# Delta rule of a hybrid encoder layer: the four-tap convolutions computed two tiles at a time on the four 64x64 quarters of TensorE's array

## What was changed

Two tiles, p and p+1, are convolved together. The diagonal matrices shrink to 64 columns, and each tap becomes four 64x64 matmuls over 512 columns: low rows to low columns and high rows to high columns for tile p in one bank, low to high and high to low for tile p+1 in the other bank. The host rolls the columns of w_in and the taps of every second tile by 64, so that the crossed quarters put the channels back in place. In pre blocks a pair is projected over three steps (6, then 2 and 5, then 3 matmuls) and convolved in the fourth. In own blocks each tile is still projected in one step; the pair (q, q+1) is convolved two steps after the start of q, right behind `level`, and the next projection of that (even) step moves to the step's end; the one of the odd step stays in its place. The tanh and SiLU of q stand in the step of the convolution, those of q+1 in the step behind it. Some small work of ScalarE and GpSimd changes its place too (`softplus`, `x_scale`, `u_part`).

```diff
@@ -142,7 +142,8 @@
                 SPRE = npre // 2
                 T = NTOK // 128
                 TPRE = npre * TT
-                dgw = SB(s1, "dgw", [128, 12, 4, 128], BF16)
+                dgw = SB(s1, "dgw", [128, 12, 4, 64], BF16)
+                id64 = SB(s1, "id64", [128, 64])
...
                         it = [("f", p) for p in range(8)] + [("h", 0)]
-                        at = (0, 2, 4, 6, 8, 10, 12, 14, 15, 16)
+                        at = (0, 2, 4, 6, 8, 10, 12, 13, 15)
                     else:
                         it = [("f", p) for p in range(8)]
                         at = range(0, 17, 2)
                     for i, (k_, p_) in enumerate(it):
-                        ITEMS.append((k_, s_, p_, 16 * s_ + at[i], 16 * s_ + at[i + 1]))
+                        ITEMS.append((k_, s_, p_, 16 * s_ + at[i]))
 
                 NPW, NCV, NSI, NSQ, PREV = [], [], [], [], []
-                PROJ, COPY, CONV, SILU, last = {}, {}, {}, {}, {}
-                for q, (k_, s_, p_, a0, a1) in enumerate(ITEMS):
+                PROJ, COPY, CONV, TANH, SILU, last = {}, {}, {}, {}, {}, {}
+                for q, (k_, s_, p_, a0) in enumerate(ITEMS):
                     NPW.append(sum(i[0] in "fh" for i in ITEMS[:q + 1]))
                     NCV.append(sum(i[0] == "f" for i in ITEMS[:q + 1]))
                     NSI.append(sum(i[0] in "fg" for i in ITEMS[:q + 1]))
                     NSQ.append(sum(i[0] == "f" and not 4 <= i[2] < 8 for i in ITEMS[:q + 1]))
                     PREV.append(last.get(p_) if k_ == "f" else None)
-                    for a in range(a0, a1):
-                        PROJ[a] = (q, a - a0, a1 - a0)
-                    if k_ != "g":
-                        COPY[a1 - 1] = q
                     if k_ == "f":
                         last[p_] = q
-                        CONV[a1] = q
-                    if k_ != "h":
-                        SILU[a1] = q
+                    if k_ == "h":
+                        PROJ[a0] = ((q, 0, 8),)
+                        COPY[a0] = q
+                    elif k_ == "g":
+                        PROJ[a0] = ((q, 0, 8),)
+                        TANH[a0 + 1] = SILU[a0 + 1] = SILU.get(a0 + 1, ()) + (q,)
+                    elif p_ % 2 == 0:
+                        if s_ >= SPRE:
+                            PROJ[a0], PROJ[a0 + 1] = ((q, 0, 8),), ((q + 1, 0, 8),)
+                            cv = a0 + 2
+                            COPY[a0], COPY[a0 + 1] = q, q + 1
+                            TANH[cv] = SILU[cv] = (q,)
+                        elif s_ == SPRE - 1 and p_ == 6:
+                            PROJ[a0], PROJ[a0 + 1] = ((q, 0, 8),), ((q + 1, 0, 8),)
+                            cv = a0 + 2
+                            COPY[a0], COPY[a0 + 1] = q, q + 1
+                            TANH[cv] = SILU[cv] = (q,)
+                        else:
+                            PROJ[a0] = ((q, 0, 6),)
+                            PROJ[a0 + 1] = ((q, 6, 8), (q + 1, 0, 5))
+                            PROJ[a0 + 2] = ((q + 1, 5, 8),)
+                            cv = a0 + 3
+                            COPY[a0 + 1], COPY[a0 + 2] = q, q + 1
+                            TANH[cv] = SILU[cv] = (q,)
+                        CONV[cv] = q
+                        SILU[cv + 1] = (q + 1,)
+                        if cv % 16 != 11:
+                            TANH[cv + 1] = (q + 1,)
+                        else:
+                            TANH[cv] = (q, q + 1)
...
-                    def project(q, k, w):
-                        kind, s, p, a0, a1 = ITEMS[q]
+                    def project(q, k0, k1):
+                        kind, s, p, a0 = ITEMS[q]
                         bank = ps[q % 2]
                         U = uT[s % 2]
-                        if k == 0:
+                        if k0 == 0:
                             if q == first_item(s):
                                 e.wait_ge(s_u, 4 * (s + 1))
                             if s == 0 and p == 0:
@@ -545,33 +569,39 @@
                                 else:
                                     e.wait_ge(s_si, NSI[q - 2])
                         if kind == "h":
-                            if k == 0:
-                                for i in range(4):
-                                    for kt in range(8):
-                                        m = e.matmul(bank[:, 4 * i:4 * i + 4], lhsT=Wc(kt, 1536 + 128 * i, 1664 + 128 * i), rhs=U[:, kt, 508:512],
-                                                     start=(kt == 0), stop=(kt == 7))
-                                m.then_inc(s_pj, 1)
+                            for i in range(4):
+                                for kt in range(8):
+                                    m = e.matmul(bank[:, 4 * i:4 * i + 4], lhsT=Wc(kt, 1536 + 128 * i, 1664 + 128 * i), rhs=U[:, kt, 508:512],
+                                                 start=(kt == 0), stop=(kt == 7))
+                            m.then_inc(s_pj, 1)
                             return
-                        for kt in range(8 * k // w, 8 * (k + 1) // w):
+                        for kt in range(k0, k1):
                             if kind == "g":
                                 m = e.matmul(bank[:, 0:512], lhsT=U[:, kt, p * 128:(p + 1) * 128], rhs=Wc(kt, 3072, 3584), start=(kt == 0), stop=(kt == 7))
                             else:
                                 c0 = 1536 + 128 * ftile(p)
                                 m = e.matmul(bank[:, 0:512], lhsT=Wc(kt, c0, c0 + 128), rhs=U[:, kt, :], start=(kt == 0), stop=(kt == 7))
-                        if k == w - 1:
+                        if k1 == 8:
                             m.then_inc(s_pj, 1)
 
                     def convolve(q):
-                        kind, s, p, a0, a1 = ITEMS[q]
-                        e.wait_ge(s_prw, NPW[q])
+                        kind, s, p, a0 = ITEMS[q]
+                        e.wait_ge(s_prw, NPW[q + 1])
                         if q == 0:
                             e.wait_ge(s_ms, 1)
                         if PREV[q] is None:
-                            e.wait_ge(s_dgw, p + 1)
-                        if PREV[q] is not None:
-                            e.wait_ge(s_hl, NCV[PREV[q]])
+                            e.wait_ge(s_dgw, p + 2)
+                        else:
+                            e.wait_ge(s_hl, NCV[PREV[q + 1]])
+                        one, two = ps[q % 2], ps[1 - q % 2]
                         for j in range(4):
-                            m = e.matmul(ps[q % 2][:, 0:512], lhsT=dgw[:, p, j, :], rhs=prw[:, p, j:j + 512], start=(j == 0), stop=(j == 3))
+                            on = dict(start=(j == 0), stop=(j == 3))
+                            e.matmul(one[LO, 0:512], lhsT=dgw[LO, p, j, :], rhs=prw[LO, p, j:j + 512], **on)
+                            m = e.matmul(one[HI, 0:512], lhsT=dgw[HI, p, j, :], rhs=prw[HI, p, j:j + 512], **on)
+                            if j == 3:
+                                m.then_inc(s_pc, 1)
+                            e.matmul(two[HI, 0:512], lhsT=dgw[LO, p + 1, j, :], rhs=prw[LO, p + 1, j:j + 512], **on)
+                            m = e.matmul(two[LO, 0:512], lhsT=dgw[HI, p + 1, j, :], rhs=prw[HI, p + 1, j:j + 512], **on)
                         m.then_inc(s_pc, 1)
...
+                            early = a in CONV and ITEMS[CONV[a]][1] >= SPRE
+                            late = a in PROJ and a % 2 == 0 and ITEMS[PROJ[a][0][0]][1] >= SPRE
                             if 0 <= m < T // 2:
                                 level(m, lst)
+                            if early:
+                                convolve(CONV[a])
                             if 0 <= hs - 9 < T:
                                 chain(hs - 9, st)
                             if 0 <= hs - 5 < T:
@@ -600,14 +634,18 @@
                                 columns(hs // 4)
                             if st == 2 and hs % 4 == 3 and 0 <= hs // 4 < NSB:
                                 decays(hs // 4)
-                            if a in CONV:
+                            if a in CONV and not early:
                                 convolve(CONV[a])
-                            if a in PROJ:
-                                project(*PROJ[a])
+                            if not late:
+                                for x_ in PROJ.get(a, ()):
+                                    project(*x_)
                             if 0 <= m < T // 2:
                                 level_late(m, lst)
                             if TPRE <= hs - 5 < T:
                                 pre_own(hs - 5, st)
+                            if late:
+                                for x_ in PROJ[a]:
+                                    project(*x_)
...
-                            if a in SILU:
-                                silu(SILU[a])
+                            for q in TANH.get(a, ()):
+                                silu(q)
```

(33 more changed lines are left out.)

## The computation

```python
def causal_short_conv(x, w):              # CONV_K = 4
    L = x.shape[1]
    xp = jnp.pad(x, ((0, 0), (CONV_K - 1, 0), (0, 0)))
    y = xp[:, 0:L] * w[0]
    for j in range(1, CONV_K):
        y = y + xp[:, j:j + L] * w[j]
    return jax.nn.silu(y)

# in reference(), per layer
u = rms_norm(h, mix_norm_gain[layer])
proj = u @ w_in[layer]                    # (2, 8192, 1024) @ (1024, 3592)
aq, ak, av, dqkv, dgate, da, db = jnp.split(proj, SPLITS, axis=-1)
dqkv = causal_short_conv(dqkv, dn_conv_w[layer])
dq, dk, dv = jnp.split(dqkv, 3, axis=-1)
# -> chunked gated delta rule (chunks of 64, triangular solve per chunk),
#    gated by silu(dgate); attention; output projection; relu^2 feed-forward
```

## The kernel as it stood

| what | us |
|---|---|
| median of 3 runs (lowest, highest) | 1595.28 (1590.92, 1601.01) |
| the profiled execution, its time | 1593.34 |
| its span (core 3) | 1592.3 |
| spans of cores 0, 1, 2, 3 | 1479.1, 1581.5, 1589.8, 1592.3 |
| spans of cores 4, 5, 6, 7 | 1477.6, 1581.1, 1585.7, 1591.1 |
| TensorE busy on core 3 | 1400.5 (88%) |
| ScalarE, GpSimd, VectorE busy on core 3 | 826.9, 817.1, 745.7 |
| core 3, 200 to 600 us (pre blocks): TensorE busy | 372.0 of 400 |
| core 1, 420 to 540 us (own blocks): TensorE busy | 117.8 of 120 |

### Its profile

How to read it: one execution, slowest core, us unless ns; L and a number is a source line. 1 busy time by engine, 2 the same in 40 slices (tenths; PEclk the granted TensorE clock), 3 DMA queues, 4 the chain that set the end, 5 groups by cost and what they waited for, 6 DMA issues and landing times. The chain is left out here.

```text
span 1592.3 us, 47259 instructions; the slowest of 8 cores (1477.6 to 1592.3 us)
## 1 busy us (share of the span) xinstructions
PE 1400.5 (88%) x17318; PEld 851.7 (53%) x17318; DVE 745.7 (47%) x1435; ACT 826.9 (52%) x1524; POOL 817.1 (51%) x1099
## 2 busy tenths in 40 slices
PE   1788999999999999999999774888787899999999
PEld 1345555555555555555555553344343686577564
DVE  0438666666666766656566886223245300000101
ACT  4455766657666566665556564655545342242220
POOL 3656566665677556655544332977321362243130
PEclk9999999999999999999999875999998899999999
DMA  7634233222332223313010220665568602012101
GB/s 211 208 101 140 75 95 95 83 69 80 101 101 82 69 82 121 121 47 103 29 55 2 94 82 17 197 210 158 191 220 275 218 2 80 14 68 80 53 15 66
DMA packets 55602, 163.61 MB, mean 103 GB/s; under 512 B 5952, under 2 KB 5952, under 8 KB 54336
## 3 DMA queue, kind: packets, MB, share of 16 engines
q1 hardware_dynamic: 55360, 160.41, 31.8%
HBM read 143.61 MB, written 16.78 MB: 101 GB/s over the span
## 5 line engine op out<-in xcount | busy, mean ns | idle before, releaser
L560 PE MATMUL ps<-uA,WW 128*128 128x512 bf16 x1120 | 284.9, 384 | 4.9 <-ACT WW L684 4.9
L1887 POOL TENSOR_TENSOR aT<-arena 128x256 bf16<-128x256 f32 x192 | 117.6, 615 | 183.0 <-ACT arena L1835 182.7
L560 PEld LDWEIGHTS ps<-uA,WW 128*128 128x128 bf16 x1120 | 106.9, 99 | 120.0 <-issue 14.4
L574 PE MATMUL ps<-prw,dgw 128*128 128x512 bf16 x560 | 148.4, 388 | 17.4 <-ACT prw L734 16.5
L624 ACT ACTIVATE ABt<-ps 128x1024 bf16<-128x1024 f32 x128 | 130.6, 1020 | 51.9 <-PE ps L370 39.1
L743 ACT ACTIVATE thb<-ps 128x512 f32<-128x512 f32 x152 | 90.6, 596 | 126.9 <-PE ps L574 126.7
L1055 POOL TENSOR_TENSOR uA<-arena,rbc 128x1024 bf16<-128x1024 f32 x60 | 141.2, 2353 | 0.5 <-DMA arena<-xsT 0.5
L734 ACT ACTIVATE prw<-ps 128x512 bf16<-128x512 f32 x140 | 83.2, 595 | 111.2 <-PE ps L560 110.6
L1835 ACT ACTIVATE arena<-ps 128x256 f32<-128x256 f32 x192 | 73.4, 384 | 115.4 <-PE ps L1782 109.6
L786 DVE TENSOR_TENSOR XY<-ps,XY 128x512 bf16<-128x512 f32 x160 | 109.7, 686 | 24.8 <-PE ps L398 23.6
L927 DVE SCALAR_TENSOR_TENSOR cvT<-thb,ps 128x512 bf16<-128x512 f32 x64 | 44.0, 687 | 138.3 <-ACT thb L743 138.3
(11 more groups left out here) (281 smaller groups left out, 3617.0 us busy)
## 6 DMA issues: line engine op xcount, KB each, us to landing
arena<-w_ff SPq DMA_DIRECT2D x64, 512.0 KB, 5.3
arena<-xsT SPq DMA_DIRECT2D x60, 512.0 KB, 3.9
xtok<-xs SPq DMA_DIRECT2D x56, 512.0 KB, 3.7
arena<-w_in SPq DMA_DIRECT2D x28, 512.0 KB, 4.6
out<-arena SPq DMA_DIRECT2D x24, 512.0 KB, 3.9
arena<-out SPq DMA_DIRECT2D x22, 512.0 KB, 5.5
arena<-xs SPq DMA_DIRECT2D x12, 512.0 KB, 6.4
WW<-xs SPq DMA_DIRECT2D x8, 512.0 KB, 6.0
```

Of the source, the lines that this page charges most:

```text
L560: m = e.matmul(bank[:, 0:512], lhsT=Wc(kt, c0, c0 + 128), rhs=U[:, kt, :], start=(kt == 0), stop=(kt == 7))
L574: m = e.matmul(ps[q % 2][:, 0:512], lhsT=dgw[:, p, j, :], rhs=prw[:, p, j:j + 512], start=(j == 0), stop=(j == 3))
L1887: e.tensor_tensor(out=aT[ob % 2][:, ft, :], in0=rz[z % 2], in1=rz[z % 2], op=ALU.mult).then_inc(s_aT, 1)
```

## Expected

TensorE was taken as the limit (93% and 98% busy). Core 1, slowest: 1581 + 5 x 10 (own blocks) - 5 x 3 (pre blocks) = 1616, plus a few us for median above span: 1618 us, range 1572 to 1642.

## Timing with the edit

The kernel now needs 9.6% more time.

| | before | after |
|---|---|---|
| median us | 1597.07 (1590.92 to 1601.01) | 1747.6 (1746.43 to 1758.79) |
| spans of cores 0, 1, 2, 3 | 1479.1, 1581.5, 1589.8, 1592.3 | 1655.8, 1746.9, 1694.6, 1662.9 |
| a pre block of 512 tokens, core 3 | 50.1 | 46.9 |
| a full own block of 512 tokens, core 1 | 72.8 | 108.3 |
| TensorE busy in that own block | 71.0 | 78.3 |

The ratio is 1.096, 95% interval 1.090 to 1.102: the kernel is 9.6% slower. (The block times are the distance between the recurrence's writes of Vw in tiles four apart, which VectorE does once a tile. The full own block is the same one in every kernel, from the 21st to the 25th write on core 1. The block ahead of it, from the 17th to the 21st write, holds a little less work, as hardly any outputs are made in it yet; it takes 71.9 us before and 108.9 us after.) Core 1, a core with few pre and many own blocks, is now the slowest.

The account below looks back on a forecast made before the run.

Parts of the forecast that it names:

- the pairs of convolutions get cheaper: Convolutions on TensorE: if four quarters stream side by side, a pair costs about 0.9 us instead of 1.7.
- The rival in which the quarters do not overlap: Convolution pairs on TensorE: the four quarters do not overlap and the kernel takes over 1640 us; no separate chance given.
- the pre blocks give 3 us each: Pre blocks: some 3 us saved per block, counted for 13 on core 3, 10 on core 2, 5 on core 1.
- the odd steps wait, and core 1 becomes the slowest: Own blocks: odd-step projections wait for the SiLU of q+1 in the same step; core 1 becomes slowest at 1616 us.
- how long the odd steps wait: Six odd steps of each own block: a wait of about 2.5 us each, 15 us a block.
- the one step shown: Profiled step before the change: TensorE would reach the projection at 497.29, VectorE ends the SiLU at 499.86.
- the even steps were taken as free: Own blocks, late projections of even steps: no wait was counted; only the six odd steps were priced.
- half clock was left out: Odd steps of own blocks: nothing fills TensorE's wait, priced at about 2.5 us, with no clock term.
- The sum: Own blocks: 15 us of odd waits against 5 us saved by convolution pairs, about +10 us a block.
- The strongest way to the other side: Own blocks: ScalarE and VectorE run ahead, odd wait under 1 us, kernel about 1565 us; faster by over 1% 0.18.

## Review

### Why the prediction was right about the direction and far too low in size

The forecast was 1618 us, 1.4% slower, range 1572 to 1642. The kernel took 1747.6 us, 9.6% slower.

**The main cause.** In own blocks a projection waits for the SiLU that empties its PSUM bank, and the change puts that SiLU into the projection's own step. A full own block of core 1 goes from 72.8 to 108.3 us, and core 1, with nine 256-token blocks of its own, from 1581.5 to 1746.9 us. With both SiLUs of a pair in the step of their convolution, and nothing else altered, the kernel takes 1619.0 us and the block 81.2 us; with the own blocks put back to the old order it takes 1586.7 us and the block 75.2 us. With the same late SiLU put into the kernel before it takes 1677.0 us and the block 91.6 us.

**Right: the pairs of convolutions get cheaper.** I took about 0.9 us a pair against 1.7 us. Four quarters start within 0.03 us of each other and a tap follows the next after 0.21 us: about 0.88 us, and 0.99 to 1.05 us until the next group on the whole array starts. The Trainium skill, page "TensorEngine Tiling (Array Packing)", section "Key Properties", says that different tiles of the array can execute in parallel, and the trace agrees. The rival in which the quarters do not overlap and the kernel takes over 1640 us is out: the time lies on its side, but for another reason.

**Half right: the pre blocks give 3 us each.** A block went from 50.1 to 46.9 us on core 3, but I counted this for all 13 pre blocks of core 3 and all 5 of core 1, 39 and 15 us. The blocks that are projected while the pipeline fills gave nothing: as their own projections begin, core 3 is 30.6 us ahead of the kernel before and core 1 only 3.8 us. With the own blocks in the old order core 3 ends at 1566.8 us, 26 us earlier than before. (Core 2 projects 4 own blocks, not the 3.5 that I counted, 1024 projection matmuls; this moves its sum by 5 us and not the slowest core.)

**Right: the odd steps wait, and core 1 becomes the slowest.** The odd steps are those whose projection needs the bank of the second tile of the pair. The order of the loss was read correctly from one step of the kernel before.

**Wrong by size: how long the odd steps wait.** I took the 2.5 us of the one step shown for all six. It was a step of the shorter kind. The six waits of a full own block are 2.24, 3.22, 2.66, 3.89, 2.31 and 4.22 us, 18.5 us together against my 15: in the steps of the three longer ones ScalarE has one or two more copies (Sbf, Em, in some of them Yt) to make before it comes to the tanh.

**Wrong: the even steps were taken as free.** Their projection was moved to the end of the step, and I let its SiLU be done by then. It waits 1.05, 1.76, 2.13 and 3.55 us in four of the eight steps, 8.5 us a block. These four stay when both SiLUs of a pair stand in the step of the convolution, which is most of why that kernel is still 1.5% slower than before.

**Wrong: half clock was left out.** I wrote that nothing fills a wait and priced it at its length alone. Behind the waits of 3 us and more, and behind some from 2.1 us on, the granted clock falls to about 0.50 (1.2 GHz), and eight projection matmuls take up to 3.57 instead of 1.89 us. This costs 10 us a block: TensorE is busy 78.3 us there, against 68.0 us for the same matmuls with the odd waits gone (clock 0.98). Filling the odd waits with matmuls whose result nobody reads took 9.1 us off the block (10.8 us off the block ahead) while the SiLUs came no earlier. The Trainium skill, page "TensorE: Matmul & The Clock Gate", section "What's actually happening", describes two states of the clock, 1.2 GHz after idleness and 2.4 GHz under load, and the trace agrees: around a wait of 3.55 us, stretches of 2 us read 0.50 behind the wait and 1.00 ahead of it.

**The sum, mended.** Own block of core 1: 18.5 (odd waits) + 8.5 (even waits) + 10.3 (half clock) + 1.2 (other idle time: 30.0 us in all against 1.8 before, less the waits) - 3.0 (TensorE's saved work, 71.0 to 68.0) = 35.5 us, which is the measured difference (108.3 less 72.8; it closes because the terms are split from the block's idle and busy time). I had +10. Of the 5 us that six pairs should save only 3.0 show as less busy time. The kernel that gives the 68.0 us still runs one projection at half clock behind a wait of 3.55 us, 3.18 instead of 1.89 us; that is 1.3 us that belong to half clock. The rest, some 0.7 us, is about what the six pairs take longer than 0.88 us each, since the next group on the whole array starts 0.99 to 1.05 us after their first tap.

**The strongest way to the other side**, in which ScalarE and VectorE run ahead during the late projection of the even step and the change pays everywhere, failed on ScalarE's order: at the end of the even step it waits for the late projection to copy its result to prw, so it enters the odd step with nothing done ahead. In one such step the copy starts only at 512.88 us, three more copies follow, and the tanh starts at 515.37 us, while TensorE has been idle since 513.7 us.

### What to carry to other kernels

When a change alters at which step a buffer is released, write down for every later user whether the release lies in its own step or a whole step ahead, and price each kind of step from its own rows: the engines' fixed orders add up to several us that no busy share shows. A wait on a TensorE that was full can cost more than its length: behind the waits above 3 us the granted clock was at half, and the projection behind took up to 3.57 instead of 1.89 us. And where the slowest core has few of the blocks that gain and many of those that lose, do the sum for each core, and leave out the blocks that only fill the pipeline: with pairs in the pre blocks alone core 3 gained 26 us, but the kernel only 0.5%, because core 1 ends last.

### What the runs showed of the hardware

- Four 64x64 matmuls of 512 columns, on all four quarters and into two PSUM banks, start within 0.03 us of each other and repeat every 0.21 to 0.22 us; two of them repeat every 0.22 us. The third and the fourth quarter cost no time here.
- Going from full-array matmuls to quarters and back costs about 0.21 us a visit: with single convolutions on quarters it takes 1.30 us from the start of the full-array group in front to the projection behind, against 1.09 us with the convolution on the whole array. The Trainium skill, page "TensorEngine Tiling (Array Packing)", section "Key Properties", says that a change of the tiling mode drains the engine; the trace agrees as far as this gap goes.
- TensorE idle for 3.55 us: granted clock 0.64 in the 2 us in which it idles, 0.50 in the next 4 us, though it works in nearly all of them. In two full own blocks of the changed kernel the waits of up to 1.76 us left the next projection at 1.89 us, those of 2.13 to 2.66 us gave 1.89 to 3.55 us, and those above 3 us 3.38 to 3.57 us. Length alone does not decide near 2 us: in the kernel before with late SiLUs a wait of 2.11 us was followed by 3.36 us and one of 2.36 us by 1.89 us. With dummy matmuls in the waits the projections behind them stayed at 1.89 us.
